# Six of the 22 pairs of up-projection tiles computed by Strassen's scheme

### What does this kernel compute?

```python
D_MODEL, SEQ, D_FF, DEPTH = 1024, 512, 2816, 2

def conv_ffn(x, w_up, conv_w, conv_b, w_down):
    hdn = x @ w_up                              # (512 x 1024) @ (1024 x 5632)
    hdn = causal_dwconv(hdn, conv_w, conv_b)    # 3 taps along the tokens
    val, gate = jnp.split(hdn, [D_FF], axis=-1)
    return (jax.nn.gelu(gate) * val) @ w_down
```

### What does the change do?

In rounds 2 to 7 of the up stage of each layer, the second pair of tiles (r = 2, 3) is computed by Strassen's scheme in the form with shared sums. The two units are taken as a 2 x 2 matrix of blocks (half of the input channels by tile), the activations as 2 x 2 blocks (half of the channels by half of the tokens). Seven products of 4 blocks x 3 matmuls of 256 columns take the place of 48 matmuls of 512 columns. They go to banks 4 to 7. POOL makes four sums of weights for each pair and the low part of the first unit, ACT the high parts, DVE the three other low parts; ACT copies four intermediate states of the banks to SBUF, and DVE adds four pairs of results into banks 2 and 3. The four sums of the activations are made once a layer by DVE, at the start of the stage. The stages of the pair are given free together, when the last low part is there. The side sums for the down stage come later than before. POOL's loop over the rounds is written out, and its small `waiter` operation is gone there.

```diff
--- before.py
+++ after.py
@@ -45,6 +45,8 @@
 OWN = FOLD_UNITS + REST
 JIT = 4
 FOLD_STAGES = 6
+PAIR_FIRST, PAIR_END = 2, 8
+UP_PAIRS = PAIR_END - PAIR_FIRST
 SLOTS = 4
 QUAD = 32
 PIECES = 4
...
@@ -63,6 +65,7 @@
 GATE_BANK = (4, 0, 5, 1)
 NEXT_BANK = (2, 3, 6, 7)
 LAST_BANK = (1, 2)
+SIDES_AT = {3: (0,), 5: (1,), 7: (2, 3), 8: (4, 5), 9: (6, 7)}
 TILE_ORDER = [[(0, 0), (0, 1), (1, 0), (1, 1), (2, 0), (3, 0), (2, 1), (3, 1)],
               [(t, half) for t in range(4) for half in range(2)]]
 EARLY = 2 * P
...
@@ -518,16 +537,50 @@
                 pool.tensor_tensor(unit[:, :, 0, :], unit[:, :, 0, :], unit[:, :, 1, :], ALU.add)\
                     .then_inc(first_summed, 1)
 
+            def pair_sums(layer, i):
+
+                ph = phases[f"up{layer}"]
+                if i == PAIR_FIRST:
+                    pool.wait_ge(norm_ready, (2 * layer + 1) * 2 * QT)
+                top, low = (stage[:, ph.slots[r] % SLOTS, :].rearrange("p (b n) -> p b n", b=2) for r in (2, 3))
+                for r in (2, 3):
+                    pool.wait_ge(unit_loaded[ph.slots[r] % SLOTS], ph.fills(i, r) * 16)
+                pool.tensor_tensor(pair_sum[:, 1, :], low[:, 0, :], low[:, 1, :], ALU.add)
+                pool.drain()
+                pool.tensor_tensor(pair_sum[:, 0, :], pair_sum[:, 1, :], top[:, 0, :], ALU.subtract)\
+                    .then_inc(pair_summed, 1)
+                pool.tensor_tensor(low[:, 0, :], top[:, 0, :], low[:, 0, :], ALU.subtract)
+                pool.drain()
+                pool.tensor_tensor(pair_sum[:, 2, :], top[:, 1, :], pair_sum[:, 0, :], ALU.subtract)\
+                    .then_inc(pair_summed, 1)
+                at = ph.slots[2] % SLOTS
+                pool.wait_ge(pair_high, (layer * UP_PAIRS + i - PAIR_FIRST) * 4 + 1)
+                for c in range(0, UNIT, UNIT // PIECES):
+                    to = slice(c, c + UNIT // PIECES)
+                    piece = pool.tensor_tensor(w_lo[:, at, to], stage[:, at, to], w_hi[:, at, to].bitcast(F32),
+                                               ALU.subtract)
+                piece.then_inc(plain_low, 1)
+
+            def pair_released(layer, i):
+
+                pool.wait_ge(pair_low, (layer * UP_PAIRS + i - PAIR_FIRST + 1) * 3)
+                pool.sem_inc(unit_split, 2)
+
             for name, ph in phases.items():
                 if ph.own:
                     pool.drain()
                     pool.sem_inc(unit_split, OWN)
                     for i in range(PRE):
                         first_sums(int(name[-1]), i)
-                for i in rounds(pool, ph):
+                is_up = name.startswith("up")
+                for i in range(ph.iters) if is_up else rounds(pool, ph):
                     for r, place_at in enumerate(ph.slots):
                         s = place_at % SLOTS
                         if r < ph.own:
+                            continue
+                        if is_up and PAIR_FIRST <= i < PAIR_END and r >= 2:
+                            if r == 2:
+                                pair_sums(int(name[-1]), i)
                             continue
                         high, low = (w_hi, w_lo) if place_at < SLOTS else (far_hi, far_lo)
                         pool.wait_ge(unit_loaded[s], ph.fills(i, r) * 16)
...
@@ -543,6 +596,8 @@
                         pool.drain()
                         for c in range(0, UNIT, UNIT // PIECES):
                             to = slice(c, c + UNIT // PIECES)
+                            if is_up and PAIR_FIRST < i <= PAIR_END and r == 0 and c == UNIT - UNIT // PIECES:
+                                pair_released(int(name[-1]), i - 1)
                             piece = pool.tensor_tensor(low[:, s, to], stage[:, s, to], high[:, s, to].bitcast(F32),
                                                        ALU.subtract)
                         piece.then_inc(unit_split, 1)
...
@@ -900,10 +955,56 @@
                 ph = phases[name]
                 square_phase(name, n, banks[0:4], {0: lambda: turn_tile(n, 2, 1), 1: lambda: turn_tile(n, 3, 1)},
                              lambda r: pe.wait_ge(ln_lo, low_of(n, r, 0)), EARLY)
-                with pe.Fori(1, ph.iters) as i:
+                def up_tile(i, r):
+                    pe.wait_ge(tile_read[name], i * 4 + (r - 3))
+                    whole_tile(ph, i, r, r, x_hi, x_lo)
+
+                def half_product(r, part, bank, hi, lo, first, last):
+
+                    at, out = ph.slots[r] % SLOTS, banks[bank][:, part_of(0)]
+                    for k in range(KT // 2):
+                        c = part * UNIT // 2 + k * P
+                        pe.matmul(out, w_hi[:, at, c:c + P], hi[:, k, :], start=first and k == 0, stop=False,
+                                  skip_group_check=True)
+                        pe.matmul(out, w_hi[:, at, c:c + P], lo[:, k, :], start=False, stop=False,
+                                  skip_group_check=True)
+                        mm = pe.matmul(out, w_lo[:, at, c:c + P], hi[:, k, :], start=False,
+                                       stop=last and k == KT // 2 - 1, skip_group_check=True)
+                    return mm
+
+                def corner(rows_half, cols_half):
+                    ks = slice(rows_half * KT // 2, (rows_half + 1) * KT // 2)
+                    return x_hi[:, ks, part_of(cols_half)], x_lo[:, ks, part_of(cols_half)]
+
+                def up_pair(i):
+
+                    before = layer * UP_PAIRS - PAIR_FIRST
+                    pe.wait_ge(pair_joined, i + (before + 1))
+                    pe.wait_ge(plain_low, i + (before + 1))
+                    half_product(2, 0, 4, *corner(0, 0), True, False).then_inc(pair_product, 1)
+                    half_product(2, 1, 6, *corner(1, 0), True, True).then_inc(pair_product, 1)
+                    pe.wait_ge(half_ready, (layer + 1) * 4)
+                    pe.wait_ge(pair_low, i * 3 + (before * 3 + 1))
+                    pe.wait_ge(pair_kept, i * 4 + (before * 4 + 1))
+                    half_product(3, 0, 4, half_hi[1], half_lo[1], False, False).then_inc(pair_product, 1)
+                    half_product(3, 1, 5, half_hi[0], half_lo[0], True, False).then_inc(pair_product, 1)
+                    pe.wait_ge(pair_low, i * 3 + (before * 3 + 2))
+                    pe.wait_ge(pair_kept, i * 4 + (before * 4 + 2))
+                    half_product(2, 0, 4, half_hi[2], half_lo[2], False, True).then_inc(pair_product, 1)
+                    half_product(2, 1, 7, half_hi[3], half_lo[3], True, True).then_inc(unit_used, 1)
+                    pe.wait_ge(pair_low, i * 3 + (before * 3 + 3))
+                    pe.wait_ge(pair_kept, i * 4 + (before * 4 + 3))
+                    half_product(3, 0, 5, *corner(1, 1), False, True).then_inc(unit_used, 1)
+
+                for r in range(4):
+                    up_tile(1, r)
+                with pe.Fori(PAIR_FIRST, PAIR_END) as i:
+                    up_tile(i, 0)
+                    up_tile(i, 1)
+                    up_pair(i)
+                with pe.Fori(PAIR_END, ph.iters) as i:
                     for r in range(4):
-                        pe.wait_ge(tile_read[name], i * 4 + (r - 3))
-                        whole_tile(ph, i, r, r, x_hi, x_lo)
+                        up_tile(i, r)
 
             def fold_product(layer, step, r, part, pos, bank, first, last):
 
...
@@ -1354,22 +1455,106 @@
                 dve.drain()
                 dve.sem_inc(fold_sides_ready, 1)
 
+            def half_sums(n):
+
+                to = half_sum[n][:]
+
+                def corner(tile, rows_half, cols_half):
+                    ks = slice(rows_half * KT // 2, (rows_half + 1) * KT // 2)
+                    return tile[:, ks, part_of(cols_half)].bitcast(F32)
+
+                if n in (0, 2):
+                    plus, minus = ((0, 1), (0, 0)) if n == 0 else ((1, 1), (0, 1))
+                    dve.tensor_tensor(to, corner(x_hi, *plus), corner(x_hi, *minus), ALU.subtract)
+                    dve.drain()
+                    dve.tensor_tensor(to, to, corner(x_lo, *plus), ALU.add)
+                    dve.drain()
+                    dve.tensor_tensor(to, to, corner(x_lo, *minus), ALU.subtract).then_inc(half_summed, 1)
+                else:
+                    plus, minus = ((1, 1), half_sum[0]) if n == 1 else ((1, 0), half_sum[1])
+                    dve.tensor_tensor(to, corner(x_hi, *plus), minus[:], ALU.subtract)
+                    dve.drain()
+                    dve.tensor_tensor(to, to, corner(x_lo, *plus), ALU.add).then_inc(half_summed, 1)
+                dve.drain()
+
+            def half_low(layer, n):
+
+                dve.wait_ge(half_high, layer * 4 + (0, 2, 1, 3)[n] + 1)
+                dve.tensor_tensor(half_lo[n][:], half_sum[n][:], half_hi[n][:].bitcast(F32),
+                                  ALU.subtract).then_inc(half_ready, 1)
+
+            def pair_count(layer, i):
+                return layer * UP_PAIRS + i - PAIR_FIRST
+
```

(164 more changed lines are left out.)

### What did one profiled run look like?

How to read it: one execution, slowest core, us unless ns; L and a number is a source line. 1 busy time by engine, 2 the same in 40 slices (tenths; PEclk the granted TensorE clock), 3 DMA queues, 4 the chain that set the end, 5 groups by cost and what they waited for, 6 DMA issues and landing times.

```text
span 1233.7 us, 17046 instructions
## 1 busy us (share of the span) xinstructions
PE 1227.1 (99%) x5733; PEld 997.7 (81%) x5733; DVE 725.3 (59%) x1096; ACT 439.7 (36%) x731; POOL 705.0 (57%) x950
## 2 busy tenths in 40 slices
PE   9999999999999999999999999999999999999998
PEld 6887777788888888888888778888888888888887
DVE  6555556464545654899743375274553444799742
ACT  4445444222212222664244484012222112564141
POOL 7554557719887776300377556928887777200273
PEclk9999999999999999999999999999999999999999
DMA  5222223303233223766153222312323324676121
GB/s 200 71 68 69 68 103 102 120 1 115 90 102 102 97 90 119 248 205 195 52 170 103 71 84 86 120 52 88 115 87 102 96 91 136 200 220 199 64 95 60
DMA packets 74195, 137.45 MB, mean 111 GB/s; under 512 B 4272, under 2 KB 52976, under 8 KB 73632
## 3 DMA queue, kind: packets, MB, share of 16 engines
q1 hardware_dynamic: 73088, 134.23, 33.5%
q10 hardware_dynamic: 1056, 2.58, 0.6%
HBM read 134.60 MB, written 2.20 MB: 111 GB/s over the span
## 4 chain that ended last, share of the span: by engine, by line
PE 97%; ACT 1%; DVE 1%; DMA 1%; issue 0%; DVEq 0%; ACTq 0%; SPq 0%
PE bank L560 19%; PE bank L562 19%; PE bank L561 19%; PE bank L916 4%; PE bank L917 4%; PE bank L918 4%; PE bank L579 4%; PE bank L581 4%; PE bank L580 4%; PE bank L854 2%; PE bank L861 2%; PE bank L856 2%; PE bank L675 2%; PE bank L662 1%; PE bank L588 1%; PE bank L646 1%
## 5 line engine op out<-in xcount | busy, mean ns | idle before, releaser
L546 POOL TENSOR_TENSOR w_lo<-stage,w_hi 128x256 fp32r<-128x256 f32 x624 | 454.2, 760 | 23.0 <-issue 1.5
L540 POOL TENSOR_SCALAR w_hi<-stage 128x1024 fp32r<-128x1024 f32 x156 | 170.2, 1091 | 256.5 <-PE bank L581 166.2
L560 PE MATMUL bank<-x_hi,w_hi 128*128 128x512 f32 (+1 forms) x712 | 275.7, 387 | 0.0
L561 PE MATMUL bank<-x_lo,w_hi 128*128 128x512 f32 (+1 forms) x712 | 275.3, 387 | 0.0
L562 PE MATMUL bank<-x_hi,w_lo 128*128 128x512 f32 (+1 forms) x712 | 275.3, 387 | 0.0
L1316 DVE SCALAR_TENSOR_TENSOR tmp<-bank,cols,tmp 128x511 f32<-128x511 f32 x88 | 65.5, 745 | 203.7 <-ACT tmp L1746 203.7
L1746 ACT ACTIVATE tmp<-bank,cols 128x512 f32<-128x512 f32 x88 | 64.0, 778 | 294.6 <-PE bank L562 273.0
L561 PEld LDWEIGHTS bank<-x_lo,w_hi 128*128 128x128 f32 x712 | 133.7, 188 | 27.3
L560 PEld LDWEIGHTS bank<-x_hi,w_hi 128*128 128x128 f32 x712 | 133.7, 188 | 27.1
L562 PEld LDWEIGHTS bank<-x_hi,w_lo 128*128 128x128 f32 x712 | 133.7, 188 | 26.9
L560 PE MATMUL bank<-in_hi,w_hi 128*128 128x512 f32 x312 | 130.0, 417 | 0.0
(11 more groups left out here) (224 smaller groups left out, 2103.7 us busy)
## 6 DMA issues: line engine op xcount, KB each, us to landing
stage<-w_square SPq DMA_DIRECT2D x163, 512.0 KB, 3.3
stage<-w_down SPq DMA_DIRECT2D x52, 512.0 KB, 3.9
stage_far<-w_down SPq DMA_DIRECT2D x24, 512.0 KB, 4.5
rows<-norm_rows SPq DMA_DIRECT2D x4, 1024.0 KB, 5.5
outT<-x SPq DMA_DIRECT2D x7, 256.0 KB, 2.0
x<-xT SPq DMA_DIRECT2D x3, 512.0 KB, 6.8
p_in<-pT ACTq DMA_DIRECT2D x2, 512.0 KB, 5.2
w_ai<-w_lru SPq DMA_DIRECT2D x1, 1024.0 KB, 8.1
```

The costliest lines, as they stand in the source:

```text
L540: whole = pool.tensor_scalar(high[:, s, :], stage[:, s, :], 1.0, 0.0, ALU.mult, ALU.add)
L546: piece = pool.tensor_tensor(low[:, s, to], stage[:, s, to], high[:, s, to].bitcast(F32), ALU.subtract)
L560: pe.matmul(out, w_hi[:, s, c:c + P], m_hi, start=first, stop=False)
L561: pe.matmul(out, w_hi[:, s, c:c + P], m_lo, start=False, stop=False)
```

### How fast was the old version?

| | |
|---|---|
| time, median of 3 | 1236.63 us (1235.01 to 1236.75) |
| the profiled execution's own time, its span | 1235.44 us, 1233.7 us |
| busy share of the span: PE, PEld, DVE, ACT, POOL | 99%, 81%, 59%, 36%, 57% |
| chain that ended last | PE 97%, ACT 1%, DVE 1%, DMA 1% |
| granted clock of TensorE | 9 tenths or more in all 40 slices |
| ACT copy `w_hi<-stage`, 128x1024 (down stage) | mean 1,051 ns |
| DVE subtraction `w_lo<-stage,w_hi`, 128x1024 (down stage) | mean 1,264 ns |
| DMA `stage<-w_square`, 512 KB | 3.3 us from issue to landing |

### What did the forecast say?

TensorE was taken to bound the kernel everywhere. From 1236.6 us, 10 us won by twelve pairs, 4 us of waits and 1 us for the activations' sums at the stages' starts gave 1231.6, say 1231 us, between 1226 and 1239.

### What happened to the run time?

Change in run time: +1.2%.

The changed kernel takes 1251.78 us (median of 4 runs, 1245.06 to 1254.90) against 1236.52 us: a ratio of 1.0119 (95% interval 1.0077 to 1.0161), 1.2% slower. In a second set, 4 runs more, it took 1249.67 us, a ratio of 1.012 (1.010 to 1.014). The profiled execution is its fastest, 1245.06 us, which is 8.5 us above the kernel before where the median is 15.3 us above. Its span is 9.6 us longer than that of the trace before, and the trace can explain no more than this.

The account below looks back on a forecast made before the run.

Parts of the forecast that it names:

- ring of waits: Pair rounds: from one pair's last low part through loads, POOL's work and three products, 20.7 to 21 us against 20.93 us.
- Its 1.05 us for POOL's copy: In the ring of waits: POOL's copy for its second plain tile, priced at 1.05 us within about 5 us.
- The strongest way to the other side: Pair rounds: POOL's sums near 1.9 us, loads late, ten rounds lose 1.3 us each; 1240.6 us; slower by over 0.2%: 0.15.

### Why was the prediction wrong?

The prediction was 1231 us, between 1226 and 1239, most likely faster. The kernel took 1251.8 us, 1.2% slower.

The main cause is a backlog on VectorE in the last rounds of the first layer's up stage. The change moves three things behind round 8 of that stage: side sums for the down stage, two low parts of them, and the chain of 16 small operations, 8.7 us long, that prepares the decay rates of the next mixer (before, it stood behind round 6). VectorE then reads the finished PSUM banks so late that TensorE stands still for 7.6 us (8.8 in a second trace) before round 10, and its clock is at 1.2 GHz for 5 to 6 us behind that. VectorE's queue at that place, from the side sums to the end of the chain, is 19.3 us long; with the durations that its operations have while POOL stands idle it would be 9 to 10 us, by an estimate. So the slowing of the two engines by each other is likely a part of the cause, but no run separates it. With the chain alone moved out to VectorE's idle time in attention, the kernel took 1240.6 us, 9.0 us less than the 1249.7 us of its second set. The late order of all this side work, put into the kernel before without any Strassen pair, cost 9.6 us (1245.6 us). The chain alone behind round 8 of the kernel before cost nothing (1236.5 us).

The second cause is the waits before the pairs. In the first trace of the changed kernel, whose span is 9.6 us longer than before, the pairs win 9.2 us, the wait before round 10 and the low clock behind it cost 10.1 us, and the waits before the pairs cost 8.1 us, counted from start to start of the matmuls.

- *A pair takes 10.05 us in place of 10.88, so 10 us are won over twelve.* Right: 10.07 to 10.15 us were measured, which wins 0.73 to 0.81 us a pair, 9.2 us in all.
- *A ring of waits gives back 4 us, 0.3 to 0.5 us before ten of twelve pairs: last low part of a pair, loads, POOL's four sums, its low part of the first unit.* The ring is there, but the term was mis-sized, and most of the waits lie outside the ring. TensorE waited 7.1 and 7.7 us before the pairs in the two traces of the changed kernel, 10.8 us in the one with the chain moved. 5.2 to 5.3 us of it lie before the first pair of the two layers, which no ring precedes; the rest is 0.1 to 2.1 us in four or five of the other ten pairs, and next to nothing in the others. In front of the wait of 2.1 us POOL had stood still 3.2 us for the last low part of the pair before and 1.6 us for a load, and its four sums and low part took 10.2 us beside VectorE's side sums, where the prediction had 9.2. (Its 1.05 us for POOL's copy is ACT's figure; POOL's took 1.09 us in the mean before, which changes little.) Giving the first unit's low part to VectorE as well turned the 10.8 us into 5.9 us of waits on VectorE and won 4.4 us between the medians (1236.2 us).
- *The four sums of the activations cost 0.5 us at each stage's start.* This step failed too. At the start of round 1 TensorE waits only 0.2 us. But the low parts of these sums come at the end of round 1, beside POOL's work for the first pair. POOL, after:

```profile
302.18 6.25 POOL L601 TENSOR_TENSOR w_lo<-stage,w_hi 128x256 fp32r<-128x256 f32 x4
308.39 2.27 POOL L548 TENSOR_TENSOR pair_sum<-stage 128x512 f32<-128x512 f32 x1
...
315.02 3.76 POOL L560 TENSOR_TENSOR w_lo<-stage,w_hi 128x256 fp32r<-128x256 f32 x4
```

  and VectorE at that time, the four low parts:

```profile
302.72 6.79 DVE L1483 TENSOR_TENSOR half_lo<-half_sum,half_hi 128x1024 fp32r<-128x1024 f32 x4
```

  Four pieces take 6.25 us, which take 2.83 us where VectorE leaves POOL alone, and the first sum 2.27 in place of the 1.28 to 1.30 of the other pairs. POOL works almost without a pause up to the end of its low part at 318.8, so TensorE waits in front of the first pair:

```profile
318.92 0.36 PE L967 MATMUL bank<-x_hi,w_hi 128*128 128x256 f32 x1 [2.58 <-POOL w_lo L560]
```

  The page "SBUF — State Buffer" of the Trainium skill, section "SBUF: two separate sides", tells of a port pair that VectorE, in operations with two inputs in SBUF, and GpSimd, in operations that read SBUF, lock against each other for a whole instruction. These durations agree: both engines' operations grow at once. No run took the four low parts away from this place, so that they cause this wait is read from the durations.
- *VectorE has only 10.34 of 21.80 us of work in a round, and nothing else costs.* This is the step that missed the outcome. The prediction took VectorE as free from one early round, and priced the side sums only as something that slows POOL. The work that the change moves had no term: it did not ask into which round it goes, and what stands behind it in VectorE's queue. There VectorE was busy 19.11 of 21 us, and the wait and the low clock behind it cost 10.1 us in the first trace (7.7 and 2.4). The strongest way to the other side, 1240.6 us, did not contain this either; it put the loss into the ring.

What the account leaves: with the chain moved, the kernel is 4.6 us slower than before, and the span of its trace 5.8 us longer. There the pairs win 8.9 us, and the waits before them cost 12.0 us from start to start of the matmuls (10.8 us of idle time); 1.4 us are low clock behind one such wait and 0.5 us lie behind the second up stage, where TensorE waits once more, 0.4 us, on a low part of VectorE. The remaining 0.8 us is in small pieces. The open end is larger: the changed kernel's median is 6.7 us above its first trace and its slower runs (1249.4 to 1254.9 us) have no trace, so where they lose more was not seen.

### What carries over to other kernels?

When a change moves side work to another place, add up the moved work in that place's rounds, in the engine's own order, and compare it with the time until the next read that frees a buffer: a mean busy share of 68% hid a queue of 19 us here (463.8 to 483.1). Twelve savings of 0.8 us, 9.2 us in all, were taken back here by one such wait and the low clock behind it (10.1 us). Where two engines slow each other, price the added work with durations measured side by side, not alone.

### What did the runs show of the hardware?

- Matmuls of 256 columns follow one another at 0.120 us and those of 512 at 0.227 us: half the width costs 53%, and so Strassen's seven eighths of the products become 92.6% of a pair's time (10.07 of 10.88 us).
- After 6.9, 7.6 and 8.8 us of idle time TensorE's clock was at its lower level for 5, 5 and 6 us more (0.427 us between matmuls of 512 columns). After 2.6 us of idle time it was so in one of the six such places in three traces, and not in the other five.
- A VectorE operation on 128x8 took 0.17 us while POOL stood idle, and mostly 0.5 to 1.0 us beside POOL's work; one that began inside a copy of POOL ended with it (480.00 and 479.99 us). The chain of 16 of them took 8.7 us, about as long as seven of VectorE's subtractions of 128x1024 (1.22 us).
- POOL's subtraction of four pieces took 2.83 us with VectorE out of the way and 6.25 us beside four of VectorE's subtractions of 128x1024, which took 6.79 us for four in place of about 4.9 (four times 1.22).
